# Order of TensorE's, ScalarE's and VectorE's steps in the front stage of a hybrid attention and RWKV-7 block

**Trace summary.** The page is one execution under the profiler, slowest core; times in us unless marked ns, Lnnn a source line. Parts: engine busy times, 40 slices in busy tenths (PEclk is TensorE's granted clock), DMA queues, the critical chain, the costliest instruction groups (busy, mean ns, idle before and its releaser), DMA issues.

```text
span 506.0 us, 10025 instructions; the slowest of 8 cores (495.5 to 506.0 us)
## 1 busy us (share of the span) xinstructions
PE 436.6 (86%) x4378; PEld 288.5 (57%) x4378; DVE 232.5 (46%) x340; ACT 171.6 (34%) x281; POOL 68.4 (14%) x102
## 2 busy tenths in 40 slices
PE   0888996969978978919999998999987959999994
PEld 0566763846753653408777776999964433344332
DVE  3957666544757999993422223244423150001003
ACT  4456665636434310370141112366521020111001
POOL 4982111001110001480000000011200000000000
PEclk9999997979979998977999999799986867888886
DMA  8819233143006258851364442850059999999950
GB/s 222 189 53 230 84 84 83 43 145 103 1 1 157 58 114 227 253 164 35 97 178 141 115 118 96 251 188 1 3 136 308 319 309 321 313 323 314 319 184 21
DMA packets 57083, 79.68 MB, mean 157 GB/s; under 512 B 3472, under 2 KB 25392, under 8 KB 57040
## 3 DMA queue, kind: packets, MB, share of 16 engines
q1 hardware_dynamic: 53072, 76.26, 50.8%
q10 hardware_dynamic: 3968, 2.79, 2.5%
HBM read 77.69 MB, written 1.05 MB: 156 GB/s over the span
## 4 chain that ended last, share of the span: by engine, by line
PE 57%; DVE 22%; ACT 11%; issue 7%; DMA 1%; ACTq 0%; DVEq 0%; SPq 0%
PE PS L526 22%; PE PS L701 8%; PE PS L489 5%; PE PS L541 5%; PE PS L841 3%; DVE Tt L1330 3%; ACT whi L905 3%; PE PS L852 2%; DVE stmp L1354 2%; DVE r1l L1223 2%; PE PS L788 2%; DVE XX L1373 2%; DVE wlo L1229 2%; PE PS L828 2%; PE PS L824 2%
## 5 line engine op out<-in xcount | busy, mean ns | idle before, releaser
L489 PE MATMUL PS<-r1h,whi 128*128 128x512 f32 x136 | 58.4, 430 | 17.6 <-DVE wlo L1229 15.4
L912 ACT ACTIVATE ytmp<-PS 128x512 f32<-128x512 f32 (+2 forms) x25 | 14.6, 584 | 125.0 <-PE PS L526 119.9
L489 PE MATMUL PS<-r1l,whi 128*128 128x512 f32 x136 | 55.6, 409 | 0.0
L489 PE MATMUL PS<-r1h,wlo 128*128 128x512 f32 x136 | 55.3, 407 | 0.0
L526 PE MATMUL PS<-ring,hown 128*64 128x128 f32 (+3 forms) x252 | 48.1, 419 | 4.4 <-DMA ring<-w_in 4.4
L489 PEld LDWEIGHTS PS<-r1h,whi 128*128 128x128 f32 x136 | 27.4, 201 | 34.2 <-DVE wlo L1229 14.1
L526 PE MATMUL PS<-panel,hf 128*64 128x512 f32 x128 | 36.2, 722 | 1.7 <-issue 1.7
L526 PE MATMUL PS<-panel,f 128*64 128x512 f32 x128 | 34.3, 701 | 0.0
L541 PEld LDWEIGHTS PS<-fold,ytmp 128*128 128x128 f32 x176 | 25.1, 223 | 14.0 <-issue 11.7
L526 PEld LDWEIGHTS PS<-ring,hown 128*64 128x64 f32 (+1 forms) x252 | 17.7, 139 | 23.1 <-issue 18.1
L489 PEld LDWEIGHTS PS<-r1h,wlo 128*128 128x128 f32 x136 | 27.1, 199 | 6.2
(11 more groups left out here) (241 smaller groups left out, 753.2 us busy)
## 6 DMA issues: line engine op xcount, KB each, us to landing
ring<-w_in SPq DMA_DIRECT2D x32, 512.0 KB, 5.7
panel<-w_up SPq DMA_DIRECT2D x16, 1024.0 KB, 19.5
panel<-w_down SPq DMA_DIRECT2D x16, 1024.0 KB, 16.8
raw<-w_in SPq DMA_DIRECT2D x16, 512.0 KB, 4.5
ring<-w_br SPq DMA_DIRECT2D x8, 512.0 KB, 4.3
panel<-w_br SPq DMA_DIRECT2D x4, 1024.0 KB, 9.6
panel<-w_out SPq DMA_DIRECT2D x4, 1024.0 KB, 13.7
xs<-xT SPq DMA_DIRECT2D x4, 512.0 KB, 8.8
```

Source lines behind the costliest of these rows:

```text
L489: r = mm(bank(bank_), w[n % 3][:, kc, :], x[:, kc, :], start=(kc == 0 and k == 0), stop=(kc == KC - 1 and k == 2))
L912: A(ytmp[j % 2][0:k, 0:ncol], bank(6 + j % 2)[0:k, 0:ncol], ACT.Copy).then_inc(S("job_ev"), 1)
```

**Starting point.**

| | before |
|---|---|
| time, median of 3 runs | 509.74 us (505.79 to 513.79) |
| profiled execution, its own time | 507.68 us |
| its span, slowest core (core 1) | 506.0 us |
| spans of the cores | 495.5 to 506.0 us |
| mean granted TensorE clock of the cores | 0.892 to 0.935 |
| TensorE busy | 436.6 us (86%) |
| VectorE busy | 232.5 us (46%) |
| ScalarE busy | 171.6 us (34%) |
| GpSimd busy | 68.4 us (14%) |

**Task.**

```python
h = rms_norm(x, pre_mix_g)                 # 1/sqrt(mean of squares) per row
proj = h @ w_in                            # q, k, v | r, k, v | low-rank w, a, g | gates
z = z + (z_prev - z) * rwkv_shift          # each row mixed with the row before
w_log = -softplus(-(w0 + tanh(wd) @ w_decay_up)) - 0.5      # low-rank product 1
decay = exp(-exp(w_log))
a = sigmoid(a0 + ad @ w_aaa_up)                             # low-rank product 2
kk = heads(k * k_k); kk = kk / norm(kk)
k = k * (1.0 + (a - 1.0) * k_a)
# then the delta-rule state over 8 chunks of 64 rows, attention, gates, the output
# projection and the feed-forward layer with 4096 hidden columns
```

**Modification.**

- TensorE: the low-rank products of block m + 1 now come between the two slabs of block m (those of block 1 in the middle of slab 3). `keys_back` moves from ahead of slab 11 to behind it. The matmul that sums the squares of x comes behind slab 1 instead of within it.
- ScalarE: a block is now `k_scaled`, `low_rank` of the next block, the square, a high part of the weights, the `factors` (two factors and two exponentials) of the next block, the values, a high part.
- VectorE: the keys are normalized at the start of the block that uses them, the scan of the next block comes ahead of the values.
- Squares of x: four of the eight and three sums of them were on GpSimd; ScalarE now makes all eight, VectorE all seven sums.

The context lines are cut; the parts follow the order of the file: constants, GpSimd, TensorE, ScalarE, VectorE.

```diff
 PK, PKT = 2, 4
-RMS_AT = 5
 RING = 4
...
         pool.wait_ge(S("set"), 7)
-        for kc in range(4):
-            if kc % 2 == 0:
-                pool.wait_ge(S(f"x_in{kc // 2}"), 16)
-            TT(sqt[:, kc, :], xs[:, kc, :], xs[:, kc, :], ALU.mult).then_inc(S("p_sq"), 1)
-            if kc > 0:
-                pool.wait_ge(S("p_sq"), 2 * kc)
-                TT(sqs[:, 0, :], sqs[:, 0, :] if kc > 1 else sqt[:, 0, :], sqt[:, kc, :], ALU.add).then_inc(S("p_sq"), 1)
         nm = [7]
...
            .to_broadcast([P, KC, 2 * CH]), ALU.mult).then_inc(S("hown"), 1)
-        pool.wait_ge(S("hown"), 1)
-        pool.wait_ge(S("rms0_root"), 3)
-        TT(hown[:], hown[:], rst0[:, T - 2 * CH:].unsqueeze(1).to_broadcast([P, KC, 2 * CH]), ALU.mult) \
-            .then_inc(S("hown"), 1)
         for m in range(KC):
...
             TT(kpo[:, m, :], tmp["kS"][:, OWN:T], tmp["ka"][:, OWN:T], ALU.mult).then_inc(S("kpo"), 1)
+            if m == 0:
+                pool.wait_ge(S("hown"), 1)
+                pool.wait_ge(S("rms0_root"), 3)
+                TT(hown[:], hown[:], rst0[:, T - 2 * CH:].unsqueeze(1).to_broadcast([P, KC, 2 * CH]), ALU.mult) \
+                    .then_inc(S("hown"), 1)
...
             slab_kc(0, 5, kc)
-        pe.wait_ge(S("w_lo"), 2)
-        for kc in range(KC):
-            if kc == RMS_AT:
-                pe.wait_ge(S("set"), 7)
-                pe.wait_ge(S("sqs"), 4)
-                mm(bank(7), ones[:], sqs[:, 1, :], start=True, stop=True).then_inc(S("rms0_mm"), 1)
-            slab_kc(1, 0, kc)
+        slab_mm(1, 0)
+        pe.wait_ge(S("set"), 7)
+        pe.wait_ge(S("sqs"), 7)
+        mm(bank(7), ones[:], sqs[:, 1, :], start=True, stop=True).then_inc(S("rms0_mm"), 1)
         slab_mm(2, 3)
...
-        for m in range(KC):
+        def low_rank(m):
             pe.wait_ge(S("lora"), 3)
...
                         r.then_inc(S(("w_mm", "a_mm")[e]), 1)
-            if m > 0:
-                if m == 4:
-                    head_squares(0)
-                if m == 5:
-                    keys_back()
-                pe.wait_ge(S("nk"), m)
-                slab_mm(1 + 2 * m, 0)
-                if m in (5, 7):
-                    spread_norms(m - 5)
-                pe.wait_ge(S("nv"), m + 1)
-                slab_mm(2 + 2 * m, 3)
+        low_rank(0)
+        for m in range(1, KC):
+            if m == 4:
+                head_squares(0)
+            pe.wait_ge(S("nk"), m)
+            pe.wait_ge(S("w_lo"), 2 + 2 * m)
+            for kc in range(KC):
+                slab_kc(1 + 2 * m, 0, kc)
+                if m == 1 and kc == KC // 2 - 1:
+                    low_rank(1)
+            if m + 1 < KC:
+                low_rank(m + 1)
+            if m == 5:
+                keys_back()
+            if m in (5, 7):
+                spread_norms(m - 5)
+            pe.wait_ge(S("nv"), m + 1)
+            slab_mm(2 + 2 * m, 3)
             if m == 4:
...
         w_hi(1)
-        for kc in range(4, KC):
+        for kc in range(KC):
+            if kc == KC // 2:
+                w_hi(2)
             A(sqt[:, kc, :], xs[:, kc, :], ACT.Square).then_inc(S("sq0"), 1)
-        w_hi(2)
...
-        for m in range(KC):
-            if m == 0:
-                low_rank(0)
-                k_scaled(0)
-                act.wait_ge(S("beta_ev"), 1)
-                act.dma_start(beta_t.ap(), beta[0:16, :].unsqueeze(1).to_broadcast([16, CH, BETA])).then_inc(S("beta_out"), 16)
+        def factors(m):
+            act.wait_ge(S("ta"), m + 1)
+            after(act, "bk_k", m)
+            after(act, "kpo", m)
+            A(tmp["ka"][:], tmp["ta"][:], ACT.Identity, scale=col(H_KA, m), bias=col(OH_KA, m)).then_inc(S("ka"), 1)
+            A(tmp["kb"][:], tmp["ta"][:], ACT.Identity, scale=col(H_KK, m), bias=col(H_KK, m)).then_inc(S("kb"), 1)
             act.wait_ge(S("cum"), m + 1)
-            after(act, "bk_k", m)
             A(tmp["eWi"][:], tmp["cum"][:], ACT.Exp, scale=-1.0).then_inc(S("eWi"), 1)
...
             A(eW1[:, :, 1:], tmp["cum"][:].rearrange("p (c t) -> p c t", c=NCH), ACT.Exp).then_inc(S("eW1"), 1)
+        low_rank(0)
+        act.wait_ge(S("consts"), 5)
+        factors(0)
+        for m in range(KC):
+            k_scaled(m)
             if m == 0:
-                act.wait_ge(S("consts"), 5)
-            act.wait_ge(S("ta"), m + 1)
-            after(act, "kpo", m)
-            A(tmp["ka"][:], tmp["ta"][:], ACT.Identity, scale=col(H_KA, m), bias=col(OH_KA, m)).then_inc(S("ka"), 1)
-            A(tmp["kb"][:], tmp["ta"][:], ACT.Identity, scale=col(H_KK, m), bias=col(H_KK, m)).then_inc(S("kb"), 1)
+                act.wait_ge(S("beta_ev"), 1)
+                act.dma_start(beta_t.ap(), beta[0:16, :].unsqueeze(1).to_broadcast([16, CH, BETA])).then_inc(S("beta_out"), 16)
+            if m + 1 < KC:
+                low_rank(m + 1)
             act.wait_ge(S("k_sh"), m + 1)
...
             w_hi(4 + 2 * m)
+            if m + 1 < KC:
+                factors(m + 1)
             act.wait_ge(S("nv"), m + 2)
...
                 A(flat(kd), bank(6)[:, 2 * P:4 * P], ACT.Copy).then_inc(S("kv_ev"), 1)
-            if m + 1 < KC:
-                low_rank(m + 1)
-                k_scaled(m + 1)
             if m % 4 == 3:
...
         w_low(1)
-        for i in range(4):
-            dve.wait_ge(S("sq0"), min(i + 2, 4))
-            if i == 0:
-                TT(sqs[:, 1, :], sqt[:, 4, :], sqt[:, 5, :], A_).then_inc(S("sqs"), 1)
-                continue
-            if i == 3:
-                dve.wait_ge(S("p_sq"), 7)
-            dve.wait_ge(S("sqs"), i)
-            TT(sqs[:, 1, :], sqs[:, 1, :], sqt[:, 5 + i, :] if i < 3 else sqs[:, 0, :], A_).then_inc(S("sqs"), 1)
-        w_low(2)
+        for kc in range(1, KC):
+            if kc == KC // 2:
+                w_low(2)
+            dve.wait_ge(S("sq0"), kc + 1)
+            after(dve, "sqs", kc - 1)
+            TT(sqs[:, 1, :], sqs[:, 1, :] if kc > 1 else sqt[:, 0, :], sqt[:, kc, :], A_).then_inc(S("sqs"), 1)
         dve.wait_ge(S("rms0_root"), 3)
...
         STT(tl[:, 1:T], nv[:, 0:T - 1], par[:, MU_L:MU_L + 1], tl[:, 1:T], M_, A_).then_inc(S("lora"), 1)
-        normal(nk, 0, 1)
-        normal(nv, 3, 2)
-        w_low(3)
         dve.wait_ge(S("rms0_mm"), 2)
...
         for m in range(KC):
+            normal(nk, 0, 1 + 2 * m)
+            if 3 + 2 * m < NSLAB:
+                w_low(3 + 2 * m)
             if m == 0:
...
             if m == 0:
-                dve.wait_ge(S("hown"), 2)
+                dve.wait_ge(S("hown"), 1)
             TT(bk[:, m, :, 0:CH], chunks(t["eWi"]), chunks(t["kb"]), M_)
             TT(bk[:, m, :, CH:], chunks(t["eWi"]), chunks(t["ka"]), M_).then_inc(S("bk_k"), 1)
+            if m + 1 < KC:
+                decay(m + 1)
+            normal(nv, 3, 2 + 2 * m)
             if 4 + 2 * m < NSLAB:
                 w_low(4 + 2 * m)
-            if m > 0:
-                normal(nv, 3, 2 + 2 * m)
-            if m + 1 < KC:
-                decay(m + 1)
             dve.wait_ge(S("v_sc"), m + 1)
             STT(vb[:, m, CH + 1:], nv[:, 0:T - 1], col("mu_v", m), vb[:, m, CH + 1:], M_, A_).then_inc(S("v_sh"), 1)
-            if 5 + 2 * m < NSLAB:
-                w_low(5 + 2 * m)
             if m % 4 == 3:
...
                 normed(m - 5)
-            if m + 1 < KC:
-                normal(nk, 0, 3 + 2 * m)
         for m in range(3, 6):
```

**After the run.** The kernel now needs 3.4% less time.

| | before | after |
|---|---|---|
| time, median | 509.43 us (4 runs, 505.79 to 513.79) | 490.36 us (4 runs, 489.2 to 491.16) |
| ratio | | 0.9661, 95% interval 0.9598 to 0.9725 |
| span of the slowest core | 506.0 us (core 1) | 488.5 us (core 6) |
| mean granted TensorE clock of the cores | 0.892 to 0.935 | 0.927 to 0.940 |

By the medians the kernel is 19 us faster, by the ratio 17 us (14 to 20). The timeline of VectorE in the kernel after (core 6) has these rows for the keys of blocks 2 and 3 and, at the start, for the low parts of x; the columns are start, duration, engine, line, operation, and in brackets the idle time before it with what ended it.

The account below looks back on a forecast made before the run. The prediction took a ScalarE-VectorE loop to set the front stage's pace. Gains of 8 us from pace, 8 us from two single waits and 2 us at the start, less 2 us for new waits, gave 494 us, range 486 to 503.

Parts of the forecast that it names:

- the pace: Six blocks of the front stage: 13.7 us a block falls to TensorE's 12.3, about 1.4 us each, 8 us.
- the 4.1 us wait for the squares: TensorE ahead of the head sums: block 3's squares will be ready when slab 8 ends, so 4.1 us goes.
- the wait for the attention keys: TensorE in the block stage: the moved return of the keys hides this wait, 4.2 us.
- the start: Without GpSimd's squares of x, slab 1 starts 3 to 4 us earlier; most is lost again, 2 us kept.
- the 2 us taken off for new short waits: Allowance against the 18 us gain: new short waits would cost 2 us.
- the later stages shift: After the front stage: later stages should only shift, since their transfers start when buffers come free.
- The rival: Front stage without pauses granted clock 0.8, not 0.91: some 14 us more, about 511 us with lost start; no separate chance.

**Why the prediction was right, and which of its steps missed.**

The prediction gave 494 us with a range of 486 to 503 us; measured were 490.36 us. It took off 16 us in all (18 less 2) up to the end of the block stage, where the traces show 17.6 us.

- **The main cause, right as to the pace.** Before, a loop between ScalarE and VectorE set 13.7 us a block, and TensorE needed 12.3 us by the forecast. After the change a block takes 12.14 us, and VectorE waits 19.4 us in all for TensorE's slabs where it had waited 20.3 us for ScalarE's decay, and ScalarE 28.1 us for VectorE's keys. The main cause of the gain is that TensorE no longer waits for the other two between 62 us and the end of the stage: busy for 73 of 73 us, at the full clock.
- **Which part of the change does it: both orders together.** The prediction spoke of them as one. TensorE's new order put alone into the kernel before gave a ratio of 1.0005: ScalarE still read the low-rank products at its old place, and the keys stayed 13.7 us apart. It even lost what the return of the attention keys brings when moved alone (ratio 0.9902), while TensorE waited for ScalarE ahead of its low-rank products, 5.8 us in all on core 2. With the low-rank products late in an otherwise changed kernel, the undisturbed blocks kept the 12.1 us, so that the pace comes from ScalarE's and VectorE's new order. (That kernel kept the moved return of the keys and the squares on ScalarE as well, but neither sets the pace: blocks stay 13.7 us apart with the return moved alone, and 12.1 us with the squares back on GpSimd.) Yet it took 505.44 us, a ratio of 0.9902.
- **Where early products count.** Late products put tanh, square, factors and the copies of the attention keys later in ScalarE's row: with all of them late it waited 34.2 us in six blocks for them. In a plain block there is slack for that. At the places where TensorE has a job that needs ScalarE's or VectorE's result at once, there is none: it waited 2.6 us for the squares of the first four blocks, 2.3 us for the attention keys and 3.0 us for scaled keys. With the products late in blocks 3 to 7 alone the stage ended 12.8 us later than in the changed kernel; late in blocks 1 and 2 alone, 1.0 us later, and the kernel's ratio was 0.9658 beside 0.9661.
- **Wrong: the 4.1 us wait for the squares as a gain of its own.** It was added to the pace. But from the keys of block 3 to those of block 4 the distance fell by 1.0 us (14.3 to 13.3), not by 1.4 and 4.1. In blocks 2 and 3, ahead of it, TensorE had waited 0.4 and 0.9 us in all, though it was faster than the loop by 1.4 us in each: the 4.1 us were its share of the loop's slowness, come due in one piece, and were counted twice. That they are the same time is read from these distances; no run took this wait away alone.
- **Right in place, short in size: the wait for the attention keys.** The prediction gave it 4.2 us. From the keys of block 4 to those of block 5 the stage gained 6.6 us (22.2 to 15.6), with the pace's 1.6 us and half a slab at the lower clock in it. Moving the return of the keys alone brought 3.7 us there, and only 0.9 us at the end of the stage: the loop took the rest back as a longer wait for scaled keys, 6.6 us in place of 2.9. The move pays in the stage only once the loop is gone. By the timed runs it brought 5 us alone (ratio 0.9902, 3 to 7 us), and of those some 4 us aren't accounted for.
- **Mis-sized: the start.** The prediction kept 2 of 3 to 4 us for the squares taken off GpSimd. With them back on GpSimd the stage ends 3.3 us later: all of it passes on. What does cost time, 4.4 us, is that TensorE waits for the low weights of slab 4, behind VectorE's first chain; the prediction saw this chain, and charged it to the squares' account, but with the squares back on GpSimd the wait is as long, 4.3 us.
- **Wrong: the 2 us taken off for new short waits.** There were none from slab 5 on.
- **The total came near partly by luck.** From the keys of block 3 to those of block 4 the prediction had 4.5 us too much. Against that stand the 2 us taken off, 1.7 us too little up to the keys of block 1 (3.7 us measured, 2 forecast) and 1.0 us too little at the attention keys (6.6 us measured, 1.4 and 4.2 forecast).
- **Right: the later stages shift.** From the last values to the end a core takes 348.3 us before and 346.9 us after, in the median.
- **The rival did not come.** The fear was that a stage without pauses would be granted a lower clock. The rows show the reverse: 0.89, 0.89 and 0.90 before, in the stretches with pauses; 1.00 after, with none.

**What to carry to other kernels.**

When two engines hand a block to each other through single buffers, look for the engine that waits for its partner in every block: moving work on a third engine brings nothing (ratio 1.0005) until that hand-over is reordered. Then look at the blocks that are unlike the others: here 12.8 us of the stage hung mostly on waits of 2.3 to 3.0 us at three of them, and on the slow clock behind each. Don't add a long single wait of the fed engine to the gain of the pace, since it may be the same time seen twice; and look where a single wait taken away alone comes back (here 4.2 us gone, and 3.7 us more in the next long wait).

**What the runs showed of the hardware.**

The long pauses of TensorE cost more than their length. Timeline of TensorE in the kernel before, core 1, around its wait of 4.12 us:

```profile
83.08 1.94 PE L580 MATMUL PS<-sq,pick 128*32 128x512 f32 x8 [4.12 <-ACT sq L986]
...
85.97 0.63 PE L489 MATMUL PS<-r1h,wlo 128*128 128x512 f32 x1
86.39 0.63 PE L489 MATMUL PS<-r1h,whi 128*128 128x512 f32 x1
86.82 0.63 PE L489 MATMUL PS<-r1l,whi 128*128 128x512 f32 x1
```

The head sums take 1.94 us, against 1.06 us in the changed kernel, where no wait is ahead of them, and the matmuls behind start 0.43 us apart, against 0.23 us in the blocks without a pause: the level of 1.2 GHz in place of 2.4 GHz. In the granted clock the stretches with such pauses show 0.70 to 0.90. Waits of 2.3 and 2.6 us, in the kernel with early products in blocks 1 and 2 alone, had such matmuls behind them too. The short pauses had none: behind 1.78 us in the kernel before, core 1, the matmuls keep 0.23 us.

```profile
46.18 0.47 PE L489 MATMUL PS<-r1h,whi 128*128 128x512 f32 x1 [1.78 <-DVE wlo L1229]
46.49 0.40 PE L489 MATMUL PS<-r1l,whi 128*128 128x512 f32 x1
46.72 0.39 PE L489 MATMUL PS<-r1h,wlo 128*128 128x512 f32 x1
```

The Trainium skill ("TensorE: Matmul & The Clock Gate", section "Part 1: The HAM clock gate (the "warmup" mystery)") gives 1.2 GHz as the level of an idle engine and 2.4 GHz as that of a busy one. The rows behind the long pauses and those of the blocks without one agree.

GpSimd slowed VectorE in both kernels, at different places. In the changed kernel (core 6) one product of VectorE's first chain took 2.86 us; the same one took 0.68 us a block later, and 0.69 us in the first chain of the kernel before. There the same GpSimd product ran earlier (36.30 us, 3.23 us long), and VectorE's scan beside it took 2.43 us, against 1.23 us in later blocks. The rows of the changed kernel:

```profile
41.16 2.86 DVE L1295 TENSOR_TENSOR bk<-t_eWi,t_kb 128x512 f32<-128x512 f32 x1
...
52.43 0.68 DVE L1295 TENSOR_TENSOR bk<-t_eWi,t_kb 128x512 f32<-128x512 f32 x1
```

```profile
40.66 2.82 POOL L418 TENSOR_TENSOR hown<-hown,rst 128x1024 f32<-128x1024 f32 x1
```

This GpSimd product was moved there by the change, ahead of slab 4, the one wait that is left; what another place would bring wasn't tried. At the start, with GpSimd's squares gone, a low part of x took 0.96 us instead of 1.35 us, and 1.35 us again with them put back. The Trainium skill ("SBUF — State Buffer", section "SBUF: two separate sides") says that a VectorE operation with two inputs in SBUF and a GpSimd operation that reads SBUF lock a shared port pair against each other, for a whole instruction. VectorE's product agrees: it took 2.2 us more, beside GpSimd's of 2.82 us.
